# Adding each expert pass's output into x by matmuls inside the next pass, instead of by row stores and indirect gathers after the last

## The diff under test

The DRAM tensor `y_rows`, its blank fill, the stores into it, the table `out_row` of where each token's rows lie, and the four indirect DMAs that add into `x` are gone. In their place every pass p spreads the output rows of pass p-1 (zeros for the first): ACT copies `ynat` to the rounded type (`yh`), DVE takes the remainder (`yl`), PE multiplies each with the selection matrix `swT` after its third weight half into four PSUM banks, and DVE adds these banks into `x` in two operations of 1024 columns. `swT` is overwritten for the next rows only after that, and the first pass needs it to be zero. The last pass's rows go in as before.

```diff
@@ -132,8 +132,6 @@
         wts = sb("wts", NT * NE)[:, :].rearrange("p (t e) -> p t e", t=NT)
         meta = sb("meta", 2 * (2 * NE + 1) + 1, I32)
         slot_row = sb("slot_row", 1, U32)
-        out_row = sb("out_row", 2 * NT, U32)
-        y_rows = nc.dram_tensor("y_rows", (2 * NE, P, D), F32, kind="Internal").ap()
         h_rows = nc.dram_tensor("h_rows", (SEQ, D), F32, kind="Internal").ap()
 
         split, splitr = two_views("split", 2 * SPLITS * HALFP)
@@ -210,7 +208,8 @@
         sel = part(F, 3072, NT, P)
         swTr = part(Fr, 3328, NT * P)
         swT = swTr.bitcast(F32)
-        blank = part(tokens, 2 * D, D)
+        yh = part(tokensr, 2 * KD * P, D)
+        yl = part(Fr, 2048, D)
         w_row = rs[:, 32:36].rearrange("p (t c) -> p t c", t=NT)
         w_slot = rs[:, 36:37]
         hrow = part(F, 0, D)
@@ -528,11 +527,6 @@
                 pool.wait_ge(sem("pad"), 3 * (l + 1))
                 g.memset(mark[:, 0:1], 0.0).then_inc(sem("wbd_zero"), 1)
                 if l == 0:
-                    pool.wait_ge(sem("xr"), 1)
-                    g.memset(blank, 0.0).then_inc(sem("blank"), 1)
-                    pool.wait_ge(sem("blank"), 1)
-                    g.dma_start(y_rows[NE:].rearrange("o p d -> p o d"),
-                                blank.unsqueeze(1).broadcast_to([P, NE, D])).then_inc(sem("y_out"), 16)
                     for kind, a, k, cell, waits in late:
                         for name, value in waits:
                             pool.wait_ge(sem(name), value)
@@ -550,10 +544,11 @@
             pool.wait_ge(sem("ada_red"), 4)
             g.dma_start(moe_gate_bias, b_ada[1, 1, 2 * D:].unsqueeze(0)).then_inc(sem("late_bias_in"), 16)
             pool.wait_ge(sem("hnat_ps"), 2)
+            g.memset(swT, 0.0).then_inc(sem("no_outputs"), 1)
             g.memset(ynat, 0.0).then_inc(sem("no_outputs"), 1)
             g.iota(w_row[:, :, 1:2], pattern=[[P, NT], [1, 1]], base=0, channel_multiplier=1,
                    allow_small_or_imprecise_dtypes=True).then_inc(sem("no_outputs"), 1)
-            pool.wait_ge(sem("no_outputs"), 2)
+            pool.wait_ge(sem("no_outputs"), 3)
             g.memset(mark[:, 3:4], 0.0).then_inc(sem("y_sb"), 1)
             pool.wait_ge(sem("hnat"), 2)
             g.dma_start(h_rows.rearrange("(t p) d -> p t d", p=P), hnat).then_inc(sem("late_bias_in"), 16)
@@ -561,21 +556,10 @@
             pool.wait_ge(sem("late_bias_in"), 48)
             passes = pool.value_load(meta[0:1, COUNT:COUNT + 1], min_val=NE, max_val=2 * NE)
             with pool.Fori(0, passes) as p:
-                pool.wait_ge(sem("y_sb"), p + 1)
-                g.dma_start(y_rows[bass.ds(p, 1)].rearrange("o p d -> p (o d)"), ynat).then_inc(sem("y_out"), 16)
                 pool.wait_ge(sem("slot_row"), p + 1)
                 pool.value_load(meta[0:1, bass.ds(p, 1)], min_val=0, max_val=NE - 1)
                 g.indirect_dma_start(hrow, None, h_rows, bass.IndirectOffsetOnAxis(ap=slot_row[:, 0:1], axis=0))\
                     .then_inc(sem("hrow"), 16)
-            flat = y_rows.rearrange("o p d -> (o p) d")
-            pool.wait_ge(sem("out_row"), 1)
-            for r in range(2):
-                for t in range(NT):
-                    if r:
-                        pool.wait_ge(sem("x_add"), 16 * NT)
-                    g.indirect_dma_start(x[:, t, :], None, flat,
-                                         bass.IndirectOffsetOnAxis(ap=out_row[:, 2 * t + r:2 * t + r + 1], axis=0),
-                                         compute_op=ALU.add).then_inc(sem("x_add"), 16)
 
 
 
@@ -975,6 +959,18 @@
                               stop=(t == NT - 1))
                 last.then_inc(sem("swT_ps"), 1)
 
+            def spread(p):
+
+                pe.wait_ge(sem("yl"), p + 1)
+                pe.wait_ge(sem("hT_lo"), 2 * p + 2)
+                for t in range(NT):
+                    rows = swTr[:, t * P:(t + 1) * P]
+                    for half in range(2):
+                        cols = slice(half * 512, (half + 1) * 512)
+                        mm(ps[:, 2 + 2 * t + half, :], rows, yh[:, cols], start=True, stop=False)
+                        last = mm(ps[:, 2 + 2 * t + half, :], rows, yl[:, cols], start=False, stop=True)
+                    last.then_inc(sem("spread_ps"), 1)
+
             def last_spread(p):
 
                 pe.wait_ge(sem("y_sb"), p + 1)
@@ -999,9 +995,11 @@
                     half = j % 2
                     if kind == "g" and c == 0:
                         pe.wait_ge(sem("hT_lo"), 2 * p + half + 1)
+                    if kind == "g" and c == 1 and half == 0:
+                        pe.wait_ge(sem("x_add"), 2 * p + 1)
                     if kind == "d" and half == 0:
                         if c == 0:
-                            pe.wait_ge(sem("y_sb"), p + 1)
+                            pe.wait_ge(sem("x_add"), 2 * p + 2)
                         pe.wait_ge(sem("fT_lo"), p * ECHUNKS + c + 1)
                     pe.wait_ge(sem("w_lo"), p * HP + j + 1)
                     if kind == "d":
@@ -1017,6 +1015,8 @@
                             last = triple(ps[:, 2 * (c % 2) + (kind == "u"), :], hTh[:, kk, :], hTl[:, kk, :],
                                           (j % SPLITS, k * EW), EW, kk == 0, kk == KD - 1)
                     last.then_inc(sem("w_used"), 1)
+                    if j == 2:
+                        spread(p)
                     if j == ROWS_AFTER:
                         slot_rows(p + 1)
                     if j == GATHER_AFTER:
@@ -1250,7 +1250,6 @@
                     A(wh[:, n % SPLITS, :], unit(kind, c), ACT.Copy).then_inc(sem("f_hi"), 1)
 
                 norm(1, lambda: high(0))
-                act.wait_ge(sem("y_out"), 16)
                 for half, ready in enumerate(("hT_act", "hT_dve")):
                     act.wait_ge(sem(ready), 2)
                     A(hh[:, 4 * half:4 * half + 4, :], hT[:, 4 * half:4 * half + 4, :], ACT.Copy)\
@@ -1302,7 +1301,11 @@
 
             def one_pass(p):
                 for j in range(HP):
+                    if j == 0:
+                        act.wait_ge(sem("y_sb"), p + 1)
+                        A(yh, ynat, ACT.Copy).then_inc(sem("yh"), 1)
                     if j == 3:
+                        act.wait_ge(sem("spread_ps"), 2 * p + 2)
                         act.wait_ge(sem("swT_ps"), p + 1)
                         A(swTr, ps[:, 7, 0:NT * P], ACT.Copy)
                         A(w_slot, ps[:, 7, NT * P:NT * P + 1], ACT.Copy).then_inc(sem("swT"), 1)
@@ -1822,39 +1825,18 @@
                 dve.wait_ge(sem("w_exp"), 1)
                 link(v.tensor_scalar(st[:, 10:12], st[:, 8:10], 0.5, 0.5, ALU.mult, ALU.add))
                 link(v.tensor_scalar(st[:, 8:10], st[:, 8:10], -0.5, 0.5, ALU.mult, ALU.add))
-                shares = part(F, 2732, NT, 2, NE)
                 for r, w in ((0, st[:, 8:10]), (1, st[:, 10:12])):
-                    last = v.tensor_tensor(shares[:, :, r, :], one[:, :, r, :], bc(w, NE), ALU.mult)
+                    last = v.tensor_tensor(one[:, :, r, :], one[:, :, r, :], bc(w, NE), ALU.mult)
                 link(last)
-                link(v.tensor_tensor(wts, shares[:, :, 0, :], shares[:, :, 1, :], ALU.add))
+                link(v.tensor_tensor(wts, one[:, :, 0, :], one[:, :, 1, :], ALU.add))
                 v.tensor_copy(w_row[:, :, 0:1], wts[:, :, 0:1]).then_inc(sem("meta"), 1)
                 low_h(0)
                 low(0, 1)
                 low(0, 2)
-
-                first_slot = part(F, 2764, NE)
-                slot_of = part(F, 2772, NT, NE)
-                of_both = part(F, 2788, NT, 2, NE)
-                slot = part(F, 2820, NT, 2)
-                kept = part(F, 2824, NT, 2)
-                most = part(F, 2828, 1)
-                link(v.tensor_tensor(first_slot, inc, per, ALU.subtract))
-                link(v.scalar_tensor_tensor(out=slot_of, in0=first_slot.unsqueeze(1).broadcast_to([P, NT, NE]),
-                                            scalar=float(P), in1=posm, op0=ALU.mult, op1=ALU.add))
-                for r in range(2):
-                    last = v.tensor_tensor(of_both[:, :, r, :], one[:, :, r, :], slot_of, ALU.mult)
-                link(last)
-                link(v.tensor_reduce(slot.rearrange("p t r -> p (t r)"), of_both.rearrange("p t r e -> p (t r) e"), AX,
-                                     ALU.add))
-                link(v.tensor_scalar(most, inc[:, NE - 1:NE], float(P), -float(P), ALU.mult, ALU.add))
-                link(v.tensor_scalar(kept, slot, most, None, ALU.is_le))
-                link(v.scalar_tensor_tensor(out=slot, in0=slot, scalar=float(P - 1), in1=kept, op0=ALU.add, op1=ALU.mult))
-                v.tensor_copy(out_row[:, :], slot.rearrange("p t r -> p (t r)")).then_inc(sem("out_row"), 1)
                 passes = dve.value_load(meta[0:1, COUNT:COUNT + 1], min_val=NE, max_val=2 * NE)
                 with dve.Fori(0, passes) as p:
                     one_pass(p)
```

(12 more changed lines are left out.)

## What the kernel has to compute

```python
def _moe(h, w_router, wg, wu, wd):
    ...
    logits = (t @ w_router).astype(jnp.float32)
    top_val, top_idx = lax.top_k(logits, TOP_K)
    top_w = jax.nn.softmax(top_val, axis=-1)
    combine = jnp.sum(jax.nn.one_hot(top_idx, N_EXPERTS) * top_w[..., None], axis=1)
    out = jnp.zeros_like(t)
    for e in range(N_EXPERTS):
        out = out + combine[:, e:e + 1] * _swiglu(t, wg[e], wu[e], wd[e])
...
x = x + gate * f
```

## Where the time went without the edit

| | |
|---|---|
| median of 3 runs | 1476.09 us (1475.58 to 1476.86) |
| the profiled execution | 1475.58 us, span 1474.0 us |
| mean granted TensorE clock | 0.985 |
| busy PE / DVE / ACT / POOL | 1419.8 / 1242.4 / 904.0 / 45.7 us |
| share of PE in the chain that ended last | 91% |
| expert passes run (L1919 runs once in each) | 8, L1919 from 622.8 to 1462.0 us |

### Profiler output for the unedited kernel

One profiled execution on the slowest core, in us unless ns is written; L12 is line 12 of the kernel. 1 busy time (PEld: TensorE's weight loads), 2 busy tenths in 40 slices (PEclk: granted clock), 3 DMA queues, 4 the chain that ended last, 5 costly groups with the idle time before them and its releaser, 6 DMA issues.

```text
span 1474.0 us, 18431 instructions
## 1 busy us (share of the span) xinstructions
PE 1419.8 (96%) x6949; PEld 1158.2 (79%) x6949; DVE 1242.4 (84%) x1060; ACT 904.0 (61%) x802; POOL 45.7 (3%) x79
## 2 busy tenths in 40 slices
PE   4989799999989999999999999999999999999998
PEld 1775799997775788888888888888888888888885
DVE  3479687775877799999899999999999989999997
ACT  2073443343073677777777777777777777777775
POOL 1000000000000000000000000000000000000011
PEclk8999899999999899999999999999999999999998
DMA  9965659875935699999899999999999999999993
GB/s 348 360 272 195 247 182 378 292 294 204 351 115 190 247 374 371 348 397 395 333 395 393 333 397 396 383 347 393 388 339 397 394 335 395 393 332 397 396 369 80
DMA packets 195481, 484.40 MB, mean 329 GB/s; under 512 B 8854, under 2 KB 31604, under 8 KB 191348
## 3 DMA queue, kind: packets, MB, share of 16 engines
q1 hardware_dynamic: 186736, 451.17, 82.0%
q0 software_dynamic: 6480, 32.52, 5.9%
q10 hardware_dynamic: 2228, 0.22, 0.1%
HBM read 473.39 MB, written 10.49 MB: 328 GB/s over the span
## 4 chain that ended last, share of the span: by engine, by line
PE 91%; DVE 6%; ACT 1%; issue 1%; DMA 0%; ACTq 0%; DVEq 0%
PE ps L993 21%; PE ps L995 21%; PE ps L994 20%; PE ps L679 4%; PE ps L860 3%; PE ps L859 3%; PE ps L858 3%; PE ps L825 2%; PE ps L672 2%; PE ps L1032 2%; PE ps L867 1%; PE ps L868 1%; PE ps L866 1%; PE ps L606 1%; DVE tokens L1363 1%
## 5 line engine op out<-in xcount | busy, mean ns | idle before, releaser
L1867 DVE TENSOR_TENSOR split_r<-arena,split_r 128x2048 fp32r<-128x2048 f32 x339 | 770.5, 2289 | 71.9 <-ACT split_r L1294 70.1
L1294 ACT ACTIVATE split_r<-arena 128x2048 fp32r<-128x2048 f32 x338 | 648.0, 1917 | 131.9 <-PE ps L995 131.9
L993 PE MATMUL ps<-split_r,tokens_r 128*128 128x512 f32 x1280 | 505.6, 395 | 1.5 <-DVE split_r L1867 1.5
L995 PE MATMUL ps<-split_r,tokens_r 128*128 128x512 f32 x1280 | 499.4, 390 | 0.0
L994 PE MATMUL ps<-split_r,tokens_r 128*128 128x512 f32 x1280 | 498.3, 389 | 0.0
L995 PEld LDWEIGHTS ps<-split_r,tokens_r 128*128 128x128 f32 x1280 | 240.2, 188 | 51.3
L993 PEld LDWEIGHTS ps<-split_r,tokens_r 128*128 128x128 f32 x1280 | 240.4, 188 | 49.9 <-DVE split_r L1867 2.4
L994 PEld LDWEIGHTS ps<-split_r,tokens_r 128*128 128x128 f32 x1280 | 240.6, 188 | 48.0
L858 PE MATMUL ps<-tokens_r,split_r 128*128 128x256 f32 x352 | 99.2, 282 | 5.0 <-DVE hT_r L1732 5.0
L860 PE MATMUL ps<-tokens_r,split_r 128*128 128x256 f32 x352 | 100.1, 284 | 0.0
L859 PE MATMUL ps<-hT_r,split_r 128*128 128x256 f32 x352 | 100.0, 284 | 0.0
(11 more groups left out here) (333 smaller groups left out, 1350.2 us busy)
## 6 DMA issues: line engine op xcount, KB each, us to landing
arena<-in_moe_w_gate SPq DMA_DIRECT2D x57, 2048.0 KB, 9.8
arena<-in_moe_w_up SPq DMA_DIRECT2D x57, 2048.0 KB, 10.2
arena<-in_moe_w_down SPq DMA_DIRECT2D x56, 2048.0 KB, 9.4
arena<-in_w_ada POOLq DMA_DIRECT2D x10, 1536.0 KB, 10.5
arena<-in_w_ada SPq DMA_DIRECT2D x14, 1024.0 KB, 12.7
arena<-in_ffn_w_gate SPq DMA_DIRECT2D x11, 1024.0 KB, 7.5
arena<-in_ffn_w_up SPq DMA_DIRECT2D x11, 1024.0 KB, 13.1
arena<-in_ffn_w_down SPq DMA_DIRECT2D x11, 1024.0 KB, 14.7
```

The costliest lines, as they stand in the source:

```text
L993: mm(out_, xh, h, start=first, stop=False, skip_group_check=True)
L995: return mm(out_, xl, h, start=False, stop=last_, skip_group_check=True)
L1294: A(wh[:, j % SPLITS, :], piece_half(j), ACT.Copy).then_inc(sem("w_hi"), 1)
L1867: v.tensor_tensor(wl[:, j % SPLITS, :], piece_half(j), wh[:, j % SPLITS, :].bitcast(F32), ALU.subtract).then_inc(sem("w_lo"), 1)
```

## Expected

TensorE was taken to bound the expert passes: 1476.1 + 14.6 (matmuls) + 5.6 (stall) - 1.5 (removed arithmetic) = 1494.8, taken as 1494 us, range 1488 to 1500; slower 0.95.

## On the chip

The edit cost 0.7% of the run time.

The changed kernel takes 1486.10 us (median of four runs, 1485.41 to 1486.72) against 1475.84 us: 10.3 us more, a ratio of 1.007 with a 95% interval of 1.0054 to 1.0087. The profiled execution took 1489.52 us, 3.4 us above the median, so its lengths are read by stretches, not as a whole.

What follows compares the result with a forecast made beforehand.

Steps and rivals of the forecast that it cites:

- The stall of TensorE (PE) behind VectorE (DVE): At each pass's seventh weight half: DVE's added early work brings that half about 0.7 us late, 5.6 us over eight passes.
- What the removed stores, table and gathers give back: Stores and gathers give nothing beside PE; slot arithmetic before the first pass's fourth half gives back 1.5 us.
- eight matmuls a pass: On PE in the expert passes: 0.227 us each, 1.8 us a pass, 14.6 us over eight, all on the path.
- DVE had hardly any room: First four steps of a pass: 3.7 us of added DVE work meets only some 0.8 us of slack.
- The strongest way to a time that is not slower: Transfers pace the passes, hiding PE's added work; fewer writes save 1.3 us each: 1466 us; faster 0.03, same 0.02.

## Looking back

### Why the prediction was wrong

The prediction gave 1494 us, 1488 to 1500; measured were 1486.1. The direction was right. Two terms of the sum failed, by about as much each. The stall of TensorE (PE) behind VectorE (DVE) was put at 5.6 us and is worth about 1.1. What the removed stores, table and gathers give back was put at 1.5 us, and together they gave 5.5. The stall alone does not explain the miss: without any stall the forecast was 1489, still above what was measured.

**The main cause of the rise: eight matmuls a pass on an engine that had no free time.** The forecast was 0.227 us for each, 1.8 us a pass, 14.6 in all. The trace has the eight in 1.86 us. With DVE's two additions left out, so that the matmuls stay beside a copy on ACT and a subtraction on DVE, the step from pass to pass was 121.58 us; with all of the added work left out it was 119.70, 1.88 less. The changed kernel's step is 1.84 us above that of the kernel before, 121.72 against 119.88.

**The first mis-sized term: DVE's work at the start of the pass was to bring the seventh weight half 0.7 us late, 5.6 us over eight passes.** It costs 0.14 us a pass: leaving out the two additions shortened the step only from 121.72 to 121.58 us, and PE's first matmul on that half starts 0.45 us after its transposes instead of 0.36. The forecast added the durations of DVE's operations. But each starts before the one ahead is shown as ended: in the kernel before, the scaling of the output rows is listed with 1.28 us and the next operation starts 1.20 us after it (742.72 to 743.92), and two subtractions, of 2.29 us each where they stand alone, take 4.48. The three added operations, priced at 3.7 us, take 3 x 1.13 = 3.4 from start to start. In the changed kernel the nine operations from 748.12 to 761.64 us take 13.52 us, while their durations add to 2.28 + 1.22 + 2 x 2.29 + 1.21 + 2.28 + 1.21 + 0.68 + 0.69 = 14.15. The 0.63 us between is nearly the whole stall that was forecast. The Trainium skill has this in Perfetto Trace Analysis, Optimizing Scalar/DVE Operations: the profiled latency counts the fixed overhead of an instruction about twice, since its write-acknowledgement half overlaps with the next instruction; the overhead is given as about 60 ns for DVE on SBUF and about 125 ns on PSUM. The trace agrees on the overlap, with about 0.08 us at eight of the nine operations and none at one, and does not show more of it where PSUM is read.

**That DVE had hardly any room was right, and it is the part that surprises.** DVE's chain from the scaling to the seventh half ends almost exactly with PE's. With four matmuls instead of eight PE waited 0.62 us for DVE at that half, the half began 17.06 us after the scaling as before, and the kernel took 1485.8 us. Without the additions it took 1484.8. With both cuts the half began after 16.01 us, the step was 120.63 us, and the kernel took 1477.0. So the rise of the step has two causes that overlap: with all the work added it is 2.02 us above the 119.70 of a kernel with none of it. The matmuls without the additions make 1.88 of that; with the additions and only four matmuls it is still 121.71 - 119.70 = 2.01. The average, DVE busy 112.09 of 120 us, tells none of this.

**The second mis-sized term: what the removals gave.** The forecast gave back 1.5 us, for PE's wait in the first pass, and put the stores and gathers at nothing, because they run beside PE. With neither the old nor the new way in it, the kernel took 1469.2 us, 5.5 us less than the kernel before (3.5 to 7.4). The first pass holds 1.7 of it, about as forecast: it fell from 123.69 to 122.01 us, and by the same with only the slot arithmetic and the gathers left out, where PE's waits on DVE fell from 1.5 to 0.2 us. Another 7 x 0.18 = 1.3 us lie in the steps, 119.70 us for 119.88. The step stayed at 119.88 without the blank fill, and without the arithmetic and gathers, so by elimination this part lies with the stores of the output rows and DVE's wait for them, though these were not left out alone, and where in the pass it arises was not found. That leaves about 2.5 us outside of the passes.

**What stays open.** The same remainder shows in the change itself. Inside the passes the traces give 7 x 1.84 + 0.25 = 13.1 us. The times differ by 10.3 us (0.54% to 0.87%, or 8.0 to 12.8 us), so about 2.9 us were gained outside of them or are spread of the runs. Of the other three kernels without stores and gathers, those with half the matmuls and with both cuts leave 2.0 us each by the same sum, and the one without the additions 0.6. So a gain of that kind is likely, but no profile locates it. The changed kernel's first expert matmul came 2.1 us later than before (501.26 for 499.15 us), and its end was 1.5 us shorter mostly by luck of the clock: its last eight matmuls took 5.35 us at a granted clock of 0.69, in the kernel before 6.76 at 0.54. Leaving out the blank fill alone gave a ratio of 0.9993 (0.9981 to 1.0006), the arithmetic and gathers alone 0.9996 (0.9985 to 1.0006). Each could hold a part; neither is shown.

**The strongest way to a time that is not slower** was that the transfers pace the passes, since the DMA share was 1.00. It is refuted: the rate fell from 376 to 366 GB/s, the share to 0.98, and the step grew by 1.84 us. With the stores gone and nothing added the step fell by 0.18 us, not by the 1.3 that their bytes would have cost.

### What to carry to other kernels

On an engine that is busy throughout, price added work at its step from start to start; that term was right within 0.1 us a pass. Lay out the second engine's added chain operation by operation in the same way, by the distances between starts and not by the listed durations: nine operations were 0.6 us shorter than their durations, as much as the slack in question. Where two chains end together, taking work from either gains next to nothing until both are cut: here halving the matmuls gained 0.3 us of 1486, leaving out the additions 1.3, and both together 9.1. The waits in the trace show which chain is hidden only once one of them is shortened. And do not put at nothing what is removed because it runs beside the busiest engine: here it was worth 5.5 us where 1.5 were forecast.

### What the runs showed of the hardware

The granted TensorE clock in short stretches moves the end of the program by more than some terms of the sum. After the last pass PE, busy until then at a clock of 1.00, is idle for 2.8 to 2.9 us and then puts in the last pass's rows, four float32 multiplications that the trace lists as eight matmuls. In the kernel before, and in the kernel with all of the added work left out:

```profile
1463.40:1470.20 6.80, 6.76 (x8) 2.52 (x8) 4.14 (x4) 0.00 (x0) 0.00 (x0) 0.54 0.19 77
```

```profile
1460.40:1464.30 3.90, 3.69 (x8) 1.43 (x8) 3.90 (x5) 0.00 (x0) 0.00 (x0) 1.00 0.00 0
```

At a mean clock of 0.54, close to the lower level of 1.2 GHz, they take 6.76 us; at 1.00, the 2.4 GHz level, 3.69. In the six other kernels they took 5.2 to 5.4 us, and the idle time ahead was the same in all.

The stretch ahead of the first pass varies more. In the four kernels whose code is the same up to there, the first expert matmul came at 496.15 us (without the additions), 500.42 (both cuts), 501.26 (the changed kernel) and 501.69 (half the matmuls); in the kernel before it came at 499.15. The earliest has the highest mean clock from 484 to 506 us, 0.88, against 0.77 in the kernel before:

```profile
484.00:506.00 22.00, 20.46 (x113) 18.42 (x114) 16.41 (x36) 13.83 (x13) 2.26 (x5) 0.88 0.48 175
```

```profile
484.00:506.00 22.00, 20.86 (x117) 19.30 (x117) 13.94 (x50) 12.93 (x15) 2.48 (x5) 0.77 0.49 177
```

But the clock does not order the rest: with all of the added work left out it was 0.71 and the first expert matmul came at 499.07 us, with half the matmuls it was 0.77 and 501.69. What else moves this stretch was not found. The first pass varies too: without the blank fill, which leaves its code as it was, it took 125.32 us instead of 123.69.

A difference of 3 us between single profiles of this kernel outside the passes is therefore no evidence of a change. From the second pass on, where the clock is 1.00, the step repeats within 0.04 us in each kernel.
